# Reordering the first norm and the weight preparation at group ends in a fused two-block kernel

## What was changed

In the opening the mean of the first norm is put right behind the sums of squares, then one `adt`, then the diagonal, then two more `adt`. Two pairs are turned and copied ahead of the splits of parts 0 and 1; `mod_to(0)` follows those splits and comes before the other six pairs, and before the two `adt` that used to be pumped ahead of it. The number of parts held back at the end of a group is no longer one constant (3 side by side, 2 for one group) but comes from `HELD` by phase and grows by one from block to block. GpSimd's power moves with the mean.

```diff
+HELD = {0: (None, 1), 4: (3, 2), 10: (2, 3)}
...
+    do("rstd_first")
+    pump(0, 1)
+    do("norm_diag")
     pump(0, 3)
-    do("norm_diag", "h0")
+    for k2 in range(2):
+        turn_first(k2)
     pump(0, 6)
-    for k2 in range(4):
-        turn_first(k2)
-    pump(0, 8)
     mod_to(0)
-    for k2 in range(4, 8):
+    for k2 in range(2, 8):
         turn_first(k2)
...
-                w = next_block(max(0, at["used"] - 2) if kbs[0] == 0 else 0 if i < len(kbs) - 1 else 3)
+                left = 2 * (len(kbs) - i) - names.index(name)
+                w = next_block(max(0, HELD[kbs[0]][0] + 1 - left) if kbs[0] else max(0, at["used"] - 2))
...
-            w = next_block(0 if i < len(kbs) - 1 else 2)
+            w = next_block(max(0, HELD[kbs[0]][1] + 1 - len(kbs) + i))
...
-            def norm_diag(src):
-                o = SUMS[src]
-                mean(src, o)
+            def rstd_first():
+                mean("h0", SUMS["h0"])
+
+            def norm_diag():
                 w.wait_ge(*s_in["ident"].on("in"))
-                w.wait_ge(*s_pool.on(("rstd", src)))
+                w.wait_ge(*s_pool.on(("rstd", "h0")))
                 for tb in range(2):
-                    diagonal(src, stat[:, o + 10:o + 12], tb)
+                    diagonal("h0", stat[:, SUMS["h0"] + 10:SUMS["h0"] + 12], tb)
```

More of the change, by code:

```diff
@@ L2123, in x_add @@
                 e.tensor_tensor(x[:, tb, chunk(c)], ps[bank[0]][:, :], x[:, tb, chunk(c)], ALU.add).then_inc(*s_vec.up(("x_add", name, tb, c)))
-            walk(dict(split=split, adt=adt, opening=opening, mods=mods, gate_sum=gate_sum, mod_first=mod_first, norm_diag=norm_diag, half_stat=half_stat, half_diag=half_diag, half_mod=half_mod, half_low=half_low, mod_at=mod_at, split_at=split_at, angles=angles,
+            walk(dict(split=split, adt=adt, opening=opening, mods=mods, gate_sum=gate_sum, mod_first=mod_first, rstd_first=rstd_first, norm_diag=norm_diag, half_stat=half_stat, half_diag=half_diag, half_mod=half_mod, half_low=half_low, mod_at=mod_at, split_at=split_at, angles=angles,
                       reduced=reduced, tables=tables, part=part_, rope=rope, ret_scores=ret_scores, ret_values=ret_values,
@@ L2150, in root, with rstd @@
                 power(dst, event)
-            def norm_diag(src):
+            def rstd(src):
                 o = SUMS[src]
@@ L2155, in norm_diag, with rstd_first @@
                 power(stat[:, o + 10:o + 12], ("rstd", src))
+            def rstd_first():
+                rstd("h0")
             def half_stat(src, tb):
@@ L2212, in u_out @@
                     e.tensor_tensor(o, o, o, ALU.mult).then_inc(*s_pool.up(("u", g, n, tb)))
-            walk(dict(opening=opening, norm_diag=norm_diag, half_stat=half_stat, rstd=norm_diag, ret_values=ret_values, c_zero=c_zero, c_rstd=c_rstd,
+            walk(dict(opening=opening, rstd_first=rstd_first, half_stat=half_stat, rstd=rstd, ret_values=ret_values, c_zero=c_zero, c_rstd=c_rstd,
                       square=square, norm_pair=norm_pair, small_loads=small_loads, head_norm=head_norm, zp_zero=zp_zero, u_out=u_out))
```

## The program it belongs to

```
c_act = silu(c)
mod = (c_act @ ada_w[i] + ada_b[i])[:, None, :]
shift, scale, gate = jnp.split(mod, 3, axis=-1)
h = rmsnorm(x, norm_g[i]) * (1.0 + scale) + shift
proj = h @ w_in                      # q, k, v, g of the retention branch
...
x = x + gate * y
...                                  # latent attention, second block, MLP
```

## Baseline

| | us |
|---|---|
| time, median of 3 runs | 2223.76 (2223.07 to 2224.45) |
| profiled execution, its time | 2225.3 |
| profiled execution, its span | 2223.6 |
| PE busy over the span | 2198.4 (99%) |
| DVE busy | 1486.5 (67%) |
| ACT busy | 1040.2 (47%) |

### One profiled run, no edit

The page is one execution under the profiler, slowest core; times in us unless marked ns, Lnnn a source line. Parts: engine busy times, 40 slices in busy tenths (PEclk is TensorE's granted clock), DMA queues, the critical chain, the costliest instruction groups (busy, mean ns, idle before and its releaser), DMA issues.

```text
span 2223.6 us, 26735 instructions
## 1 busy us (share of the span) xinstructions
PE 2198.4 (99%) x10264; PEld 1819.5 (82%) x10264; DVE 1486.5 (67%) x1907; ACT 1040.2 (47%) x1358; POOL 99.8 (4%) x80
## 2 busy tenths in 40 slices
PE   7999999999999999999999999999999999999999
PEld 5878778878887778888888888888888888888887
DVE  7989778778876989656675555655555555454554
ACT  5545355443444455545464555445444444344442
POOL 0000000000000000000021100001000000000000
PEclk9999999999999999999999999999999999999999
DMA  9998578888886769645456554566666666666664
GB/s 358 380 339 318 167 264 293 314 280 292 293 306 233 291 240 359 227 126 178 161 172 218 151 190 143 178 190 181 189 190 189 189 190 188 191 187 190 190 189 142
DMA packets 140146, 504.02 MB, mean 227 GB/s; under 512 B 15697, under 2 KB 16241, under 8 KB 139249
## 3 DMA queue, kind: packets, MB, share of 16 engines
q1 hardware_dynamic: 139664, 502.09, 68.0%
q10 hardware_dynamic: 354, 0.22, 0.0%
HBM read 500.13 MB, written 2.11 MB: 226 GB/s over the span
## 4 chain that ended last, share of the span: by engine, by line
PE 89%; DVE 5%; DMA 3%; ACT 2%; issue 1%; SPq 0%; POOL 0%; DVEq 0%; ACTq 0%
PE ps L1099 73%; PE ps L1125 7%; PE ps L1191 3%; PE ps L1139 2%; DMA raw<-in_ret_in 2%; DVE wlo L1700 1%; DVE raw L1707 1%; DVE arena L1934 1%; DVE x L1942 1%; DMA arena<-in_ret_in 1%; ACT whi L1374 0%; PE ps L1292 0%; PE ps L1270 0%; PE ps L1269 0%; PE ps L1218 0%
## 5 line engine op out<-in xcount | busy, mean ns | idle before, releaser
L1700 DVE TENSOR_TENSOR wlo<-raw,whi 128x1024 fp32r<-128x1024 f32 (+1 forms) x711 | 867.4, 1226 | 565.6 <-ACT whi L1374 562.8
L1374 ACT ACTIVATE whi<-raw 128x1024 fp32r<-128x1024 f32 (+1 forms) x711 | 740.0, 1045 | 807.0 <-PE ps L1099 632.3
L1099 PE MATMUL ps<-whi,ahi 128*128 128x512 f32 x2466 | 781.2, 396 | 4.1 <-ACT arena L1493 3.5
L1099 PE MATMUL ps<-wlo,ahi 128*128 128x512 f32 x2466 | 765.6, 390 | 2.6 <-DVE wlo L1700 2.4
L1099 PE MATMUL ps<-whi,alo 128*128 128x512 f32 x2466 | 765.3, 390 | 0.0
L1099 PEld LDWEIGHTS ps<-wlo,ahi 128*128 128x128 f32 x2466 | 462.7, 188 | 103.2 <-DVE wlo L1700 5.3
L1099 PEld LDWEIGHTS ps<-whi,alo 128*128 128x128 f32 x2466 | 463.1, 188 | 97.4
L1099 PEld LDWEIGHTS ps<-whi,ahi 128*128 128x128 f32 x2466 | 453.7, 188 | 96.1 <-issue 4.2
L1707 DVE SCALAR_TENSOR_TENSOR raw<-raw,arena 128x1024 f32<-128x1024 f32 x184 | 223.9, 1219 | 1.0 <-DMA raw<-in_ada_t 1.0
L1125 PE MATMUL ps<-whi,ahi 128*128 128x512 f32 x254 | 99.5, 392 | 0.0
L1125 PE MATMUL ps<-wlo,ahi 128*128 128x512 f32 x254 | 98.9, 389 | 0.0
(11 more groups left out here) (224 smaller groups left out, 1331.1 us busy)
## 6 DMA issues: line engine op xcount, KB each, us to landing
raw<-in_mlp SPq DMA_DIRECT2D x256, 512.0 KB, 4.0
raw<-in_ret_in SPq DMA_DIRECT2D x188, 512.0 KB, 5.0
raw<-in_ada_t SPq DMA_DIRECT2D x184, 512.0 KB, 5.1
raw<-in_in SPq DMA_DIRECT2D x80, 512.0 KB, 4.4
raw<-in_ret_out SPq DMA_DIRECT2D x64, 512.0 KB, 5.1
raw<-in_mla_in SPq DMA_DIRECT2D x48, 512.0 KB, 4.8
raw<-in_mla_out SPq DMA_DIRECT2D x32, 512.0 KB, 4.0
raw<-in_out SPq DMA_DIRECT2D x32, 512.0 KB, 3.6
```

The lines of the kernel that those rows point to most:

```text
L1099: mm = e.matmul(acc_[:, :], (ahi, alo, ahi)[m][:, slot, kb, tb * P:(tb + 1) * P], parts[m][:, chunk(n)], start=first and m == 0, stop=False)
L1374: e.activation(high(i)[:, 0:ncol], raw_of(n)[:, 0:ncol], ACT.Copy).then_inc(*s_hi.up(i))
L1700: e.tensor_tensor(low(i)[:, 0:ncol], raw_of(n)[:, 0:ncol], high(i)[:, 0:ncol].bitcast(F32), ALU.subtract).then_inc(*s_lo.up(i))
```

## Expected

The prediction took TensorE, busy for 99% of the span, as the bound, with DMA close to full until 200 us. It summed 3.1 plus 1 to 2, less a few tenths, to about 4.1 us: 2219.7 us, range 2217.2 to 2222.8.

## Measured

Run time stayed within half a per cent, down by 0.12%.

| | before | after |
|---|---|---|
| time, median (22 runs each) | 2224.74 us (2222.18 to 2227.20) | 2221.72 us (2219.32 to 2225.92) |
| ratio | | 0.9988 (0.9982 to 0.9993) |
| profiled execution, its span | 2223.6 us | 2220.1 us |
| PE busy | 2198.4 us | 2198.3 us |

The change made the kernel faster by 0.12%, some 2.7 us. The busy time of TensorE is the same to 0.1 us, but the profile counts a slow matmul as busy, and each of the two executions has one stretch at a lower granted clock, near 122 us before and near 38 us after. Single runs of one kernel differ by several microseconds, so the time of one profiled execution is no measure of a difference of this size. Its waits are a better one, though starts and waits also shift between executions of one order, by about 1 us near 75 us.

A forecast was written before the change was run, and what follows sets the result against it.

The forecast's parts named there:

- within 0.2%: Whole kernel: the time stays within 0.2% of before, chance 0.50, against 0.42 for faster and 0.08 for slower.
- The term of 3.1 us at 119 us: Near 119 us: one more part held puts ScalarE's copies ahead of the split, removing nearly 3.1 us of TensorE's wait.
- the forecast's first step: Whole span: TensorE is busy for 99%, so time can fall only by its idle time, about 25 us in all.
- The 1 to 2 us of the opening: Opening: turns and block 0 start 3.2 us sooner, blocks 2 to 7 wait longer, and 1 to 2 us survive.
- The limit of the lead: Tightest part, split by 178.85 us, used at 184.45 us: some 4.4 us of slack; lead beyond it is lost unless DMA advances.
- The strongest way to a slower kernel: At 160 to 190 us: VectorE frees landing buffers later, DMA gaps starve TensorE, some 2225 us; slower by over 0.2% had 0.08.

## Looking back

### Why the forecast was right in its range and wrong in its sum

The forecast was 2219.7 us, 4.1 us below the 2223.76 us of before, with 2217.2 to 2222.8 us as the range and "within 0.2%" as the likeliest outcome. Measured were 2221.72 us and a ratio of 0.9988 (0.9982 to 0.9993), about 2.7 us of gain. Two terms of the sum were mis-sized and the limit was sought in the wrong place. That the outcome fell in the range is in part luck: a clock term left out (1.5 us in the profiled execution) stood against 1 to 2 us from the opening that came to nothing and 2.0 us lost at 203 us.

**Main cause.** Near 119 us TensorE had ended two groups of sums and needed their PSUM banks. ScalarE had to copy them out, but its next instruction was the split of a part (its rounding to a high half) that DMA had yet to bring: it began at 120.53 us, and TensorE went on 1.68 us later. Holding back one more part at that point puts the copies first. With this one number put back in the new kernel, TensorE's wait is 3.61 us again and the time 2224.07 us, ratio 0.9999 (0.9990 to 1.0007) to before; with all the new held numbers and the old opening the time is 2221.77 us, ratio 0.9987 (0.9978 to 0.9996). So, within these intervals, the held parts carry the whole gain, and that one number is needed for it. Alone it measured 0.9993 (0.9984 to 1.0002), which leaves its exact share open; the other held numbers were not run by themselves.

**The term of 3.1 us at 119 us.** The forecast took the wait of 3.09 us from the row and said that the copies would come ahead of the split. The mechanism was right, the size too small, because of the forecast's first step, that the time can fall only by idle TensorE time: slow matmuls count as busy. Behind that wait the old kernel's TensorE ran at a granted clock of 0.60 from 122 to 126 us, and a pair of matmuls took 1.05 us instead of 0.62 us; the new kernel shows 1.00 there. From the start of that group to the next checkpoint, at 205.30 and 200.44 us, the lead of the new kernel, by which its TensorE starts the same block earlier, grew from 3.37 to 4.86 us with no wait in either kernel, so the slow stretch was worth 1.5 us. Up to 0.3 us of that is the restart of the first pair: with the one number put back it took 0.73 us from the first pair to the second at full clock, against 0.45 us undisturbed.

Single runs show the same size, and suggest that the fall does not come in every run. Of 33 runs of the kernel before on one chip, the 13 whose mean granted clock is listed as 1.000 took 2223.05 us on average, the 15 at 0.999 took 2224.56 us and the 5 at 0.998 took 2226.07 us. Over these runs the low clock costs about 1.1 us, an estimate from their mean of 2224.19 us. On the other chip the kernel with the old opening and all new held numbers had 1.000 in all 11 runs, 2221.89 us on average, and the kernel before had it in 6 of 21, with 2223.49 us. So some 1.6 us of the gain, by few runs, stand without the clock, and about 1 us comes from it.

**The 1 to 2 us of the opening.** The forecast said that the turns would start 3.2 us sooner, that blocks 2 to 7 would wait longer, and that 1 to 2 us would survive. The turns (the matmuls that turn x in eight pairs of row blocks) started 2.8 us sooner and block 0 3.8 us sooner. Of that, 1.54 us were left at row block 3, and 0.03 us at 75 us. The new opening alone measured 2224.66 us, ratio 1.0001 (0.9992 to 1.0010): nothing survived. The step that failed is that the forecast followed the lead only through the waits for the input's low halves and stopped there. The next limit stood in the trace of before as a wait of 0.46 us at 75.07 us: TensorE waits for banks of group g, and ScalarE copies them behind a split whose part landed at 73.38 us in the old kernel and at 73.35 us in the new one. Rows of the old kernel, then of the new one:

```profile
73.38 1.06 ACT L1374 ACTIVATE whi<-raw 128x1024 fp32r<-128x1024 f32 x1 [1.38 <-DMA raw<-in_ret_in]
74.35 2.04 ACT L1493 ACTIVATE arena<-ps 128x512 f32<-128x512 f32 x4
...
75.07 0.90 PE L1099 MATMUL ps<-whi,ahi 128*128 128x512 f32 x2 [0.46 <-ACT arena L1493]
```

```profile
73.35 1.06 ACT L1379 ACTIVATE whi<-raw 128x1024 fp32r<-128x1024 f32 x1 [1.35 <-DMA raw<-in_ret_in]
74.31 2.04 ACT L1498 ACTIVATE arena<-ps 128x512 f32<-128x512 f32 x4
...
75.04 0.89 PE L1104 MATMUL ps<-whi,ahi 128*128 128x512 f32 x2 [1.19 <-ACT arena L1498]
```

A part that arrives at the same time frees the bank at the same time, and a TensorE that comes earlier only waits longer, 1.19 us instead of 0.46. In all seven profiled kernels with this order at 75 us, TensorE's group started 1.68 or 1.69 us after that split began, and the split, each time released by DMA, began at 71.88, 73.38 and 73.48 us with the old opening and at 72.42, 73.35, 73.42 and 74.49 us with the new one, so the new opening did not bring it forward. This is the same pattern as at 119 us, in a place where the change left it standing. The Trainium skill, "Trainium Architecture — The Big Picture", section "Inside one NeuronCore", says that each engine runs its own stream of instructions beside the others and meets them only at semaphores. This trace agrees: TensorE had filled group g's banks by 63 us, and the copies began at 74.31 us, when the split ahead of them in ScalarE's stream was done.

**The limit of the lead.** The forecast looked for it in weights that come too late for TensorE, found 4.4 us of slack and thought a lead of 4 us safe. TensorE never waited for a weight up to 400 us. The limit came first at VectorE's additions at the end of phase 2's side-by-side groups: they stand behind low halves of parts that landed late, and the new kernel waited 1.33 us for the third of them at 203 us and a little for the fourth, 2.0 us of lead in all, where the old one did not wait. With these four additions put ahead of the low halves the time was 2219.92 us, ratio 0.9982 (0.9973 to 0.9991); the interval overlaps that of the new kernel, so this gain is not shown. With the copies at 75 us put first as well, TensorE was 2.1 us ahead of the new kernel at that point, and lost them in waits of 1.07 us at 152 us, 0.46 us at 200 us and 0.8 us near 219 us, all for VectorE; the time was 2220.44 us, ratio 0.9985 (0.9976 to 0.9993). So in this execution a lead carried past 75 us was taken back later as well, in waits for VectorE.

**The sum as it came out.** In the two profiled executions the lead was 0.03 us at 75 us; it grew to 3.37 us at 119 us, 3.09 us of it the wait; 1.5 us came from the slow stretch, which makes 4.86 us; 2.0 us went at 203 us, which leaves 2.8 us. Another 0.7 us came behind 220 us, where the change does nothing, so it is no part of the effect; the spans differ by 3.5 us. Over all runs the gain is 2.7 us, with 1.6 to 4.0 us as its interval. The strongest way to a slower kernel, gaps in the DMA stream from landing buffers that VectorE frees late, did not happen: the DMA share from 150 to 200 us was 0.98, against 0.99 before, and no wait for weights came.

### What to carry to other kernels

When an engine that frees a buffer also prepares data that DMA brings, its order decides who waits: at a point where the critical engine needs the buffer, put the release ahead of the next piece that may not have landed. A lead at the start of a stretch that a full DMA stream paces has to be followed through every later meeting point of the two, for each small wait in the old trace (here 0.46 us) marks a place that can take it all. And price a wait with the slow matmuls that follow it in the trace, not by its own length.

### What the runs showed of the hardware

The fall of TensorE's clock behind a wait cost about half as much as the wait itself near 119 us (1.5 us behind 3.09 us), and the new opening brought a fall of its own: all five profiled kernels with the new opening show one between 37 and 51 us, and none of the three with the old opening does. In the kernel before, the fall followed 3.09 us without work at 119 us. In the kernel after, one followed waits of 1.11 us that ended at 29.87 us and of 2.00 us that ended at 37.64 us; windows of TensorE in the kernel after (us, busy, granted clock, DMA share, GB/s):

```profile
36.00:40.00 4.00, 2.36 (x7) 0.81 1.01 384
40.00:44.00 4.00, 4.00 (x15) 0.76 0.81 285
```

That fall cost next to nothing, since the next wait for an input's low half shrank by about as much: 0.45 us in the kernel after, against 2.04 us in the run with VectorE's additions first, which kept the full clock to 46 us and began that tail at 45.31 us, not 45.42. The single runs of the kernel after agree: 15 runs at a mean granted clock of 0.999 took 2221.59 us on average and 5 runs at 1.000 took 2221.58 us. The length of a wait alone does not tell whether the clock falls. With the new opening alone the clock was low right behind a single wait of 1.76 us that ended at 76.18 us (the next pair took 1.05 us). With the old opening and all new held numbers it stayed at 1.00 behind waits of 1.43 us at 75.17 us and 2.04 us at 45.53 us. GpSimd's power of two elements for each partition is shown with 1.63 us in the kernel after and 0.73 us in the kernel before, and the diagonal still came 2.8 us sooner; spans on that engine are rough.
